# Hybrid mixer of two layers: one step of the attention behind each third of a token projection, and parts of three output tiles between the turnings and norms

## The chip, the cores and the metric

The kernel runs on one core of one Trainium2 chip. The metric is the device time of one launch in microseconds, here the median of three runs. The engines are named as in the profile: PE is TensorE (PEld its weight loads), DVE is VectorE, ACT is ScalarE, POOL is GpSimd and SP is SyncE, which issues most DMAs.

## The reference, cut to what matters

A first block of two layers (feed-forward, hybrid mixer, feed-forward) is followed by a second block with a gated delta net and a mixture of experts. The change lies in the hybrid mixer alone, which runs twice, once in each layer.

```
for l in range(DEPTH):            # DEPTH = 2
    x = x + 0.5 * swiglu_ffn(rms_norm(x, ffn1_norm_w[l]), ...)
    x = x + hybrid_mixer(rms_norm(x, mix_norm_w[l]), l, w_in[l], w_out[l], ...)
    x = x + 0.5 * swiglu_ffn(rms_norm(x, ffn2_norm_w[l]), ...)

# hybrid_mixer, h is [1, 512, 1024], w_in [1024, 3344], w_out [1024, 1024]
proj = h @ w_in
mq, mk, mv, mo, mi, mf, z, xbc, dt_raw, dq, dk, dv = jnp.split(proj, split_idx, axis=-1)
y_mlstm = jax.nn.sigmoid(mo) * rms_norm(mlstm(...), mlstm_norm_w)      # 256 columns
y = ssd_chunked(...) * jax.nn.silu(z)
y_ssm = rms_norm(y in 2 groups, ssm_norm_w)                            # 512 columns
# 4 heads, 4 blocks of 128 queries, causal: 16 (head, block) pairs
a = softmax(q1 k1 * scale + bias) - lam * softmax(q2 k2 * scale + bias)
o = rms_norm(a @ dv, subln_w) * (1.0 - lam_init)                       # 256 columns
return jnp.concatenate([y_mlstm, y_ssm, y_diff], axis=-1) @ w_out
```

## The kernel before, in words

All matmuls of the projections are made in three passes (`mm3`): weights and activations are each split into a rounded high part and a low rest, and high*high, high*low and low*high are added up. The high half of a weight tile is made by ACT (`split_act`, L414), the low half by DVE or, from the mixer's item 12 on, by POOL (`split_lo`, L191). Three such pairs of buffers are used in turn, so a tile can be split once the tile three before it is used up.

Class `Mixer` (from L1550) works through 34 items, each one half of a 1 MB block of weights. Items 0 to 25 are the input projections; 26 to 33 are the eight 128-row tiles of the output projection, whose sums stand in PSUM banks 4 to 7 in turn. An item of kind "fm" gives 128 features by 512 tokens. The items 20 to 25 are of kind "tok": 20 to 23 give z, 24 and 25 give the output gate mo. A tok item gives two tiles of 128 tokens by 256 columns, each the sum of 8 triples of 128x256 matmuls (24 matmuls), and an item of a pair uses the weights of both items of the pair.

Between the items stands other work. Every engine runs through the same list of steps, `steps` with `behind` (L1680 and L1735), and does its share of each step in that order, so this list is the order of the queue of each engine. In `behind`, the table `CUT` says how many of the steps behind an item come before the next item; the rest come after the first half of that next item ("suma", one of its two tiles).

The attention has the steps "diff" 0 to 18 for 16 pairs u of head and query block. The block's width is 128, 256, 384 or 512 keys, in turn. Step n does on

- PE (`diff_pe`, L1985): the product of probabilities and values for pair n-3, the two score products for pair n (32 rows deep, into banks 2 and 3), and the transposes of pair n-2 (L312). It waits for ACT's copies of the pairs before, and for DVE to have read banks 2 and 3 of pair n-1.
- DVE (`diff_dve`): for pair n-1 a reciprocal, a small product and the difference of the two softmax maps (L2047, L201), and then for pair n the two score maps with bias and row minimum (L2061), called L(n) below.
- ACT (`diff_act`): the scaled result of pair n-3 (L207), the copy of the transposes of pair n-2 (L2033), the two exponentials of pair n (L206).

Other steps: "mnorm" and "dnorm" are the norms of the mLSTM and the attention (0 to 3 are squares on POOL, 4 sums them on DVE, 5 to 8 scale on DVE), "zgate" is the gate of the SSM (tanh on ACT, products on DVE, then on POOL), "ssq", "sroot", "snorm" its norm, "mo" the mLSTM's gate on DVE; "turn" c transposes one of the eight 128-column tiles of the mixed result on PE, and "parts" c splits it into high (ACT, L2209) and low (DVE, L191). The output projection (`out_pe`, L1609) adds over the eight tiles in the order 2, 3, 0, 1, 4, 5, 6, 7, by triples of 128x512 matmuls; it calls position n in that order a place.

Before the change there are three diff steps per item from 21 to 24, two of them between the end of one item and the start of the next, and one between the item's two tiles. After item 25 come the rest of the steps, and the first output matmuls stand behind diff 18.

Of the kernel before, what the change touches and what calls it, by code (L numbers as in the profile page):

```python
# [1549 lines left out]
class Mixer(Dense):  # L1550
# [57 lines left out]

    def out_pe(self, e, j, places):  # L1609

        i = self.np + j
        hi, lo, _ = self.views(i)
        e.wait_ge(self.lower(i).at(("lo", i)))
        for n in places:
            c = self.order[n]
            e.wait_ge(self.V.at(("ylo", c)))
            p = mm3(e, self.k.bank[self.bank(i)][:, :], (hi[:, c, :], lo[:, c, :]), self.op(c), n == 0, n == 7)
        if places[-1] == 7:
            p.then_inc(*self.P.tick(("sum", i)))
# [29 lines left out]

    def halved(self, i):  # L1650

        return i > 20 or self.CUT.get(i - 1, 99) < len(list(self.behind(i - 1)))

    def blocks(self, i, name):
        if not self.halved(i):
# [19 lines left out]
            self.load_sp(e, i)  # L1675
        yield

    CUT = {7: 0, 13: 2, 14: 1, 15: 1, 16: 2, 17: 2, 18: 1, 21: 2, 22: 2, 23: 2, 24: 3}

    def behind(self, i):  # L1680

# [27 lines left out]
        if i == 19:  # L1709
            yield "droot", 0  # L1710
            for j in range(5):
                yield "mnorm", j
            yield "mroot", 0
        elif i == 20:
            for j in (0, 2, 1, 3):
                yield "dfin", j
            yield "diff", 0
            yield "diff", 1
        elif 20 < i < 25:
            yield "diff", 3 * (i - 21) + 3  # L1720
            if i == 24:
                yield "ssq", 1
            yield "diff", 3 * (i - 21) + 4
            yield "mnorm", i - 16
            if i == 24:
                yield "sroot", 0
            yield "diff", 3 * (i - 21) + 5
        if i in (21, 23):
            yield "zgate", i // 2 - 10
        elif i == 22:  # L1730
            yield "ssq", 0
        elif i == 24:
            yield "snorm", 0

    def steps(self):  # L1735
        yield "zero", 0
        yield from self.first()
        left = []
        for i in range(self.np):
            late = self.items[i].kind == "tok" and self.items[i].half  # L1740
            if not late and i != 2:
                yield from self.ahead(i)
            if left or i > 20:
                yield "suma", i
                yield from left
                if i == 21:
                    yield "diff", 2
            yield "sum", i
            if late:
                yield from self.ahead(i)  # L1750
            todo = list(self.behind(i))
            n = self.CUT.get(i, len(todo))
            yield from todo[:n]
            left = todo[n:]
        yield "diff", 15
        yield "turn", 2
        yield "turn", 3
        yield "mo", 0
        yield "diff", 16
        yield "parts", 2  # L1760
        yield "parts", 3
        yield "turn", 0
        yield "turn", 1
        yield "snorm", 1
        yield "diff", 17
        yield "dnorm", 0
        yield "dnorm", 1
        yield "parts", 0
        yield "parts", 1
        yield "turn", 4  # L1770
        yield "turn", 5
        yield "diff", 18
        yield "dnorm", 2
        yield "dnorm", 3
        yield "parts", 4
        yield "parts", 5
        yield "part", 0
        yield "part", 1
        for t in range(5):
            yield "dnorm", 4 + t  # L1780
        for c in (6, 7):
            yield "turn", c
            yield "parts", c
        for i in range(self.np, len(self.items)):
            yield from self.ahead(i)
            yield "sum", i

    def put(self, i):
# [37 lines left out]
    def pe(self, e):  # L1826
        k, P, S, V, K, B = self.k, self.P, self.S, self.V, self.k.K, self.k.bank
        for name, i in self.steps():
# [11 lines left out]
            elif name in ("sum", "suma") and i < self.np:  # L1840
                it = self.items[i]
                if it.kind == "fm":
                    for j in self.before_in(i, "fm"):
                        e.wait_ge(self.there(j))
                    self.fm_pe(e, i, B[self.bank(i)], 512, self.hp, lambda c: V.at(("h", c)), self.blocks(i, name))
                else:
                    for j in self.before_in(i, "tok"):
                        e.wait_ge(self.there(j))
# [1 line left out]
                        e.wait_ge(V.at(("Sd", 3, it.half)))  # L1850
                    tiles = (0, 1) if not self.halved(i) else (0,) if name == "suma" else (1,)
                    self.tok_pe(e, i, B[it.half], self.hp, lambda c: V.at(("h", c)), tiles)
            elif name == "part":
                self.out_pe(e, i, range(6))
            elif name == "sum":
                j = i - self.np
                if j >= 4:
                    e.wait_ge(V.at(("x", j - 4)))
                elif j >= 2:
                    e.wait_ge(S.at(("yd", 15)), S.at(("AT", 15)))  # L1860
                self.out_pe(e, j, range(6, 8) if j < 2 else range(8))
            elif name == "small":
                self.small_pe(e, B[6], self.l, 512, self.hp)
            elif name == "gates":
# [106 lines left out]
            elif name == "turn":  # L1971
# [9 lines left out]
                    p = k.tr(e, B[self.turn_bank(i)][:, t * 128:t * 128 + 128], self.y_of(t, i))  # L1981
                p.then_inc(*P.tick(("turn", i)))
            yield

    def diff_pe(self, e, n):  # L1985

# [77 lines left out]
    def act(self, e):  # L2064
        k, P, S, V, B = self.k, self.P, self.S, self.V, self.k.bank
        self.enter(e)
        for name, i in self.steps():
# [104 lines left out]
            elif name == "zgate":  # L2172
                e.wait_ge(S.at(("put", 21 + 2 * i, 0)), P.at(("dsum", 3)))
                for m in range(2):
                    if i:
                        e.wait_ge(V.at(("z", 0, m)))
                    act(e, v3(k.two[m], 2), self.zg(i, m), ACT.Tanh).then_inc(*S.tick(("ztanh", i, m)))
            elif name == "dnorm" and i == 4:
                e.wait_ge(V.at("drec2"))
                act(e, self.dms, self.dms, ACT.Sqrt).then_inc(*S.tick("drs2"))  # L2180
            elif name == "sA":
# [1415 lines left out]
```

## Time and profile before

| | us |
|---|---|
| median of 3 runs (3153.55 to 3157.95) | 3157.06 |
| the profiled execution | 3161.45 |
| its span, first to last instruction | 3159.6 |
| PE busy in the span | 2991.4 (95%) |
| DVE, ACT, POOL busy | 1654.1, 1064.8, 176.3 |

The stretch that the change touches is 591 to 689 us of the span in layer 0 and 1754 to 1847 us in layer 1, below called the first and the second mixer. Of a timeline, the first column is the start in us from the span's start, the second the time in us from the first start to the last end of the merged instructions, then engine, line, operation, tiles and shape, xcount, and in brackets the idle time before and what ended it.

### The profile page before, as it was taken

The numbers are of one execution on the slowest core, as the hardware profiler recorded it, in microseconds if no ns is written. First come the engines' busy times: TensorE is split into PE (matmuls) and PEld (weight loads), VectorE is DVE, ScalarE is ACT, GpSimd is POOL, SyncE is SP. The second block draws the span as 40 slices with busy tenths as digits, with TensorE's granted clock in tenths as the row PEclk, the third lists the DMA queues.
The fourth block names the chain that finished last, engine by engine and source line by source line (L and its number), as shares of the span: only waits on it lengthen the run. The fifth ranks groups of instructions, "written<-read, shape, count | busy, mean of one in ns | idle before, by whom it ended". The sixth has DMA issues, their size and how long they took to land.

```text
span 3159.6 us, 41603 instructions
## 1 busy us (share of the span) xinstructions
PE 2991.4 (95%) x17048; PEld 2327.1 (74%) x17048; DVE 1654.1 (52%) x3179; ACT 1064.8 (34%) x2151; POOL 176.3 (6%) x149
## 2 busy tenths in 40 slices
PE   8999999989999999999999999999999997988887
PEld 6888778878888888888888778888787986333333
DVE  6876774465655555555663565455654774112112
ACT  4222354453332343333453542222443542000002
POOL 0000002230000000000001220000001100000000
PEclk9999999989999999999999999999999988999999
DMA  5554411112223221222211113322211006999997
GB/s 218 194 187 173 161 66 42 45 62 94 94 104 107 97 93 69 80 81 71 103 54 41 41 67 108 106 94 80 84 67 55 2 19 251 411 421 421 421 421 324
DMA packets 66310, 444.40 MB, mean 141 GB/s; under 512 B 7492, under 2 KB 7748, under 8 KB 19656
## 3 DMA queue, kind: packets, MB, share of 16 engines
q1 hardware_dynamic: 62600, 428.89, 35.5%
q0 software_dynamic: 1696, 6.55, 0.6%
q10 hardware_dynamic: 1824, 6.29, 0.5%
q8 instruction: 135, 2.21, 0.3%
q14 instruction: 55, 0.45, 0.0%
HBM read 436.20 MB, written 5.51 MB: 140 GB/s over the span
## 4 chain that ended last, share of the span: by engine, by line
PE 74%; DVE 11%; DMA 7%; ACT 4%; SPq 3%; issue 1%; POOL 0%; ACTq 0%; DVEq 0%
PE ps L181 73%; DMA b<-in_eg 5%; DVE b L201 5%; DVE b L191 4%; SPq L155 3%; ACT b L207 2%; ACT b L414 1%; PE ps L312 1%; DVE b L725 1%; DMA b<-in_wu 1%; DVE b L196 0%; POOL b L191 0%; DMA b<-in_wd 0%; ACT L207 0%; DMA b<-in_wg 0%
## 5 line engine op out<-in xcount | busy, mean ns | idle before, releaser
L181 PE MATMUL ps<-b,b 128*128 128x512 f32 (+9 forms) x13750 | 2706.4, 385 | 123.1 <-DVE b L191 23.6
L181 PEld LDWEIGHTS ps<-b,b 128*128 128x128 f32 (+5 forms) x13750 | 2071.6, 183 | 723.4 <-issue 298.5
L191 DVE TENSOR_TENSOR b<-b,b 128x512 f32<-128x512 f32 (+8 forms) x710 | 611.7, 865 | 315.9 <-ACT b L414 206.4
L414 ACT CAST b<-b 128x1024 fp32r<-128x1024 f32 (+2 forms) x408 | 391.8, 962 | 391.5 <-PE ps L181 301.1
L191 DVE TENSOR_TENSOR b<-ps,b 128x64 f32<-128x64 f32 (+5 forms) x607 | 209.3, 359 | 248.7 <-PE ps L181 194.2
L181 PE MATMUL ps<-b 64*64 64x64 f32 (+10 forms) x2848 | 246.5, 275 | 15.8 <-DVE b L2061 6.0
L181 PEld LDWEIGHTS ps<-b 64*64 64x64 f32 (+3 forms) x2848 | 210.4, 159 | 48.7 <-issue 19.6
L207 ACT ACTIVATE b<-b 128x512 f32<-128x512 f32 (+7 forms) x288 | 153.0, 538 | 227.3 <-DVE b L201 182.8
L191 POOL TENSOR_TENSOR b<-b,b 128x1024 fp32r<-128x1024 f32 (+3 forms) x96 | 142.3, 1502 | 1322.5 <-ACT b L414 919.6
L191 DVE TENSOR_TENSOR b<-b,ps 128x512 f32<-128x512 f32 (+1 forms) x114 | 77.1, 678 | 237.0 <-PE ps L181 234.0
L201 DVE SCALAR_TENSOR_TENSOR b<-b,b 128x512 f32<-128x512 f32 (+7 forms) x300 | 176.8, 601 | 44.7 <-ACT b L207 40.2
L201 DVE SCALAR_TENSOR_TENSOR b<-ps,b 128x512 f32<-128x512 f32 (+1 forms) x216 | 117.4, 562 | 153.8 <-PE ps L181 127.5
L201 DVE SCALAR_TENSOR_TENSOR b<-ps,b,b 128x128 f32<-128x128 f32 (+3 forms) x164 | 83.5, 536 | 209.9 <-ACT b L207 114.7
L207 ACT ACTIVATE b<-b,b 128x128 f32<-128x128 f32 (+3 forms) x284 | 133.4, 504 | 168.8 <-DVE b L191 98.5
L1495 ACT CAST b<-b 128x512 fp32r<-128x512 f32 x88 | 54.5, 620 | 379.6 <-DVE b L191 379.6
L207 ACT ACTIVATE b<-ps 128x512 f32<-128x512 f32 (+5 forms) x114 | 48.6, 439 | 346.3 <-PE ps L181 344.9
L201 DVE SCALAR_TENSOR_TENSOR b<-b,b,b 128x512 fp32r<-128x512 f32 (+3 forms) x192 | 122.2, 655 | 21.7 <-ACT b L207 18.8
L207 ACT ACTIVATE b<-ps,b 128x128 f32<-128x128 f32 (+4 forms) x174 | 65.1, 408 | 143.6 <-PE ps L181 143.6
L312 PE MATMUL ps<-b,b 128*128 128x128 f32 (+1 forms) x450 | 73.2, 301 | 19.1 <-DVE b L201 8.2
L312 PEld LDWEIGHTS ps<-b,b 128*128 128x128 f32 (+1 forms) x450 | 54.3, 152 | 49.5 <-issue 23.6
L1061 ACT COPY b<-ps 128x128 f32<-128x128 f32 x240 | 59.7, 268 | 74.2 <-PE ps L181 65.1
L725 DVE CUSTOM_DVE_ANT_0 b<-b,b,b 128x1024 f32<-128x1024 f32 x64 | 80.5, 1277 | 0.0
(105 smaller groups left out, 524.9 us busy)
## 6 DMA issues: line engine op xcount, KB each, us to landing
b<-in_eg SPq DMA_DIRECT2D x64, 1024.0 KB, 27.0
b<-in_eu SPq DMA_DIRECT2D x64, 1024.0 KB, 26.4
b<-in_ed SPq DMA_DIRECT2D x64, 1024.0 KB, 26.9
b<-in_wg SPq DMA_DIRECT2D x44, 1024.0 KB, 4.8
b<-in_wu SPq DMA_DIRECT2D x44, 1024.0 KB, 4.8
b<-in_win SPq DMA_DIRECT2D x40, 1024.0 KB, 4.8
b<-in_wd SPq DMA_DIRECT2D x48, 768.0 KB, 4.3
b<-in_wmod SPq DMA_DIRECT2D x24, 1024.0 KB, 6.3
```

Source lines behind the costliest of these rows:

```text
L155: e.h.dma_start(self.slots[i][:, 0:w], src).then_inc(*self.landed[i].tick(n, 16))
L181: return e.h.matmul(out, l, r, start=start, stop=stop)
L191: return e.h.tensor_tensor(out, a, b, op)
L201: return e.h.scalar_tensor_tensor(out, a, s, b, op0, op1)
L207: return e.h.activation(out, a, f, bias=bias, scale=scale)
L312: return e.h.transpose(out, i, self.K["ident"][0:n, 0:n])
L414: e.h.copy(hi, src).then_inc(*self.S.tick(("hi", i)))
L725: p = e.h.tensor_tensor_reduce(self.tmp[:, 1024 * c:1024 * c + 1024], w, self.crow[:, 1024 * c:1024 * c + 1024], 0.5, k.col("bmod", i), AL ...
L1061: e.h.copy(self.LB[q][:, 0:128], B[:, 0:128]).then_inc(*S.tick((s, j, "L", lev + 1)))
L1495: e.h.copy(self.ahi[:, f - self.f0[grp], :], t).then_inc(*S.tick(("ahi", f)))
```

## The change

- Items 21 to 25 are cut into three pieces of their 16 triples (`THIRDS`: 4, 6 and 6 for the first item of a pair, 5, 6 and 5 for the second), computed by a new function `third_pe`. Behind each piece stands one diff step: 2, 3, 4 behind the pieces of item 21, and so on to 14, 15, 16 behind those of item 25. A table `LATE` puts the other steps behind them.
- After item 25 the order of turnings, parts and norms is another, and pieces of the output tiles 0, 1 and 2 (banks 4, 5, 6) stand between them: tile 0 places 0, 1 ahead of diff 17; tile 1 places 0, 1 behind diff 18; then places 4, 5 and 2, 3 of both; and places 0, 1, 4 of tile 2. The splits of items 27 and 28 come from these places too. The square root of dnorm on ACT has a step of its own, "dnroot", behind the parts 0 and 1.
- On POOL the products of the second zgate come ahead of the low half of item 26, and dnorm's squares 0 and 1 ahead of the low half of item 27.

```
     def out_pe(self, e, j, places):
+        if not places:
+            return
...
-        return i > 20 or self.CUT.get(i - 1, 99) < len(list(self.behind(i - 1)))
+        return self.CUT.get(i - 1, 99) < len(list(self.behind(i - 1)))
...
-    CUT = {7: 0, 13: 2, 14: 1, 15: 1, 16: 2, 17: 2, 18: 1, 21: 2, 22: 2, 23: 2, 24: 3}
+    CUT = {7: 0, 13: 2, 14: 1, 15: 1, 16: 2, 17: 2, 18: 1}
+    THIRDS = ((0, 4, 10, 16), (0, 5, 11, 16))
+    LATE = {21: ((), (), ()),
+            22: ((("mnorm", 5), ("zgate", 0)), (("mnorm", 6),), (("ssq", 0),)),
+            23: ((("mnorm", 7),), (("mnorm", 8),), (("zgate", 1),)),
+            24: ((), (("ssq", 1),), (("sroot", 0),)),
+            25: ((("snorm", 0),), (("turn", 2), ("turn", 3), ("parts", 2), ("parts", 3)), ())}
...
-        elif 20 < i < 25:
-            yield "diff", 3 * (i - 21) + 3
...
-            if left or i > 20:
+            if i > 20:
+                for m in range(3):
+                    yield ("third", (i, m)) if m < 2 else ("sum", i)
+                    if m == 2 and late and i < 25:
+                        yield from self.ahead(i)
+                    yield "diff", 3 * (i - 21) + 2 + m
+                    yield from self.LATE[i][m]
+                continue
+            if left:
                 yield "suma", i
                 yield from left
-                if i == 21:
-                    yield "diff", 2
...
-        yield "diff", 15
-        yield "turn", 2
-        yield "turn", 3
+        n = self.np
+        yield "snorm", 1
+        yield "part", (0, (0, 1))
         yield "mo", 0
-        yield "diff", 16
-        yield "parts", 2
-        yield "parts", 3
+        yield "dnorm", 0
+        yield "dnorm", 1
+        yield "split", n + 1
+        yield "diff", 17
+        yield "turn", 4
+        yield "turn", 5
+        yield "parts", 4
+        yield "diff", 18
         yield "turn", 0
         yield "turn", 1
-        yield "snorm", 1
-        yield "diff", 17
...
+        yield "parts", 5
+        yield "part", (1, (0, 1))
+        yield "dnorm", 2
+        yield "dnorm", 3
+        yield "part", (0, (4, 5))
+        yield "part", (1, (4, 5))
+        yield "dnorm", 4
         yield "parts", 0
         yield "parts", 1
...
-        yield "part", 0
-        yield "part", 1
-        for t in range(5):
-            yield "dnorm", 4 + t
+        yield "dnroot", 0
+        yield "part", (0, (2, 3))
+        yield "part", (1, (2, 3))
+        yield "split", n + 2
+        yield "part", (2, (0, 1, 4))
+        for t in range(4):
+            yield "dnorm", 5 + t
         for c in (6, 7):
             yield "turn", c
             yield "parts", c
...
             elif name == "part":
-                self.out_pe(e, i, range(6))
+                if i[0] == 2:
+                    e.wait_ge(S.at(("AT", 15)))
+                self.out_pe(e, *i)
...
+                self.out_pe(e, j, (6, 7) if j < 2 else (5, 2, 3, 6, 7) if j == 2 else range(8))
...
+    def third_pe(self, e, i, m):
+
+        half = self.items[i].half
+        if m == 0:
+            for j in self.before_in(i, "tok"):
+                e.wait_ge(self.there(j))
+        cut = self.THIRDS[half]
+        for n in range(cut[m], cut[m + 1]):
+            t, c = n // 8, n % 8
+            j = i - half + c // 4
+            hi, lo, _ = self.views(j)
+            e.wait_ge(self.lower(j).at(("lo", j)))
+            at = slice((2 * half + t) * 128, (2 * half + t) * 128 + 128)
+            p = mm3(e, self.k.bank[half][:, 256 * t:256 * t + 256], (self.hp(c)[0][:, at], self.hp(c)[1][:, at]),
+                    (hi[:, c % 4, :], lo[:, c % 4, :]), c == 0, c == 7)
+        if m == 2:
+            p.then_inc(*self.P.tick(("sum", i)))
...
-            elif name == "dnorm" and i == 4:
+            elif name == "dnroot":
```

PE, first mixer, inside item 21: b_122 is the work region of the mixer, b_54 the constants with the identity, b_123 to b_125 the high halves of the three weight buffers and b_126 to b_128 the low ones, b_129 and b_130 the high and low parts of h. Lines with + stand in the changed kernel alone.

```order
 L181 MATMUL ps<-b_126,b_129 128x256
 L181 MATMUL ps<-b_123,b_130 128x256
+L181 MATMUL ps<-b_122 128x64
+L181 MATMUL ps<-b_122 128x512 x2
+L312 MATMUL ps<-b_54,b_122 128x128 x2
 L181 MATMUL ps<-b_123,b_129 128x256
 L181 MATMUL ps<-b_126,b_129 128x256
```

Diff 3 (one value product, two score products 512 wide, two transposes) now stands inside item 21; before, it stood behind the whole item, and diff 4 came directly after it.

ACT, first mixer, at the end of item 21 (`128x2x256` is the copy of item 21's result, the CAST is the high half of item 23's weights):

```order
 L206 ACTIVATE b_122,b_118<-b_122,b_118 128x384 x2
+L207 ACTIVATE b_122<-ps,b_116 128x64
+L2061 COPY b_122<-ps 128x256
+L206 ACTIVATE b_122,b_116<-b_122,b_116 128x512 x2
 L207 ACTIVATE b_122<-ps 128x2x256
 L414 CAST b_123<-b_51 128x1024
-L207 ACTIVATE b_122<-ps,b_116 128x64
-L2033 COPY b_122<-ps 128x256
-L206 ACTIVATE b_122,b_116<-b_122,b_116 128x512 x2
```

ACT's share of diff 3 moved ahead of the copy of item 21 and of the split of item 23.

PE, first mixer, from diff 16 to the first output matmuls (b_147 and b_148 are the high and low parts of tile 2, b_149 and b_150 of tile 3). Before, with the turnings 2 and 3 in the x10 and 0, 1, 4 and 5 in the x11 and x12:

```order
L312 MATMUL ps<-b_54,b_122 128x128 x10
L181 MATMUL ps<-b_122 128x64 x2
L312 MATMUL ps<-b_54,b_122 128x128 x11
L181 MATMUL ps<-b_122 128x64 x3
L312 MATMUL ps<-b_54,b_122 128x128 x12
L181 MATMUL ps<-b_122 128x64 x4
L181 MATMUL ps<-b_147,b_123 128x512
```

In the changed kernel:

```order
L181 MATMUL ps<-b_125,b_130 128x256
L181 MATMUL ps<-b_122 128x64 x2
L312 MATMUL ps<-b_54,b_122 128x128 x3
L181 MATMUL ps<-b_147,b_123 128x512
L181 MATMUL ps<-b_148,b_123 128x512
L181 MATMUL ps<-b_147,b_126 128x512
L181 MATMUL ps<-b_149,b_123 128x512
L181 MATMUL ps<-b_150,b_123 128x512
L181 MATMUL ps<-b_149,b_126 128x512
L181 MATMUL ps<-b_122 128x64 x3
L312 MATMUL ps<-b_54,b_122 128x128 x12
L181 MATMUL ps<-b_122 128x64 x4
```

The last piece of item 25 and six output matmuls now stand between diff 15 and diff 17, where there were transposes and value products alone.

## Rows read from the trace of the kernel before

**Rows 1.** The page: busy time of each engine; ACT's high halves of weights (busy, mean ns).

```profile
PE 2991.4 (95%) x17048; PEld 2327.1 (74%) x17048; DVE 1654.1 (52%) x3179; ACT 1064.8 (34%) x2151; POOL 176.3 (6%) x149
...
L414 ACT CAST b<-b 128x1024 fp32r<-128x1024 f32 (+2 forms) x408 | 391.8, 962 | 391.5 <-PE ps L181 301.1
```

**Rows 2.** Waits of PE, 589 to 684 us: total us, times, longest us.

```profile
PE ps L312 <- DVE b L201: 4.1, 2, 2.8
PE ps L181 <- DVE b L2061: 3.0, 3, 1.3
PE ps L181 <- ACT b L2033: 2.8, 5, 0.7
PE ps L181 <- DVE b L191: 1.5, 1, 1.5
```

**Rows 3.** Waits of PE, 1752 to 1842 us, the row that differs.

```profile
PE ps L312 <- DVE b L201: 3.0, 2, 2.8
```

**Rows 4.** Stretches, first mixer: length, busy us of each engine, PEclk, DMA share, GB/s.

```profile
591.30:598.20 6.90, 6.90 (x54) 6.22 (x54) 4.25 (x17) 2.67 (x10) 0.00 (x0) 1.00 0.01 4
610.40:613.80 3.40, 2.03 (x9) 1.00 (x9) 3.34 (x6) 1.05 (x3) 2.14 (x2) 0.99 0.00 0
613.80:620.60 6.80, 6.80 (x27) 5.27 (x26) 4.12 (x12) 2.82 (x10) 0.00 (x0) 0.50 0.01 2
...
641.10:647.90 6.80, 6.41 (x28) 5.76 (x29) 3.89 (x19) 5.63 (x20) 0.00 (x0) 0.50 0.00 0
...
658.00:661.50 3.50, 1.12 (x11) 1.12 (x11) 3.43 (x7) 1.51 (x4) 2.04 (x3) 1.00 0.50 171
661.50:671.70 10.20, 8.88 (x35) 7.71 (x35) 6.85 (x12) 4.44 (x8) 1.23 (x2) 0.50 0.12 46
```

**Rows 5.** Stretches, second mixer, first and last of four.

```profile
1777.70:1781.10 3.40, 3.40 (x16) 3.05 (x16) 3.12 (x10) 2.04 (x6) 0.00 (x0) 0.50 0.01 2
...
1822.10:1825.50 3.40, 3.35 (x17) 3.35 (x18) 3.33 (x8) 0.17 (x1) 0.00 (x0) 0.51 0.67 280
```

**Rows 6.** Timeline of PE, first mixer.

```profile
591.28 3.12 PE L181 MATMUL ps<-b,b 128*128 128x256 f32 x24
...
616.16 5.04 PE L181 MATMUL ps<-b,b 128*128 128x256 f32 x24
...
648.44 1.85 PE L181 MATMUL ps<-b 128*128 128x64 f32 x12
...
680.56 3.02 PE L181 MATMUL ps<-b,b 128*128 128x512 f32 x12 [1.47 <-DVE b L191]
```

**Rows 7.** Timeline of DVE, first mixer: four starts of L2061, and products of L201.

```profile
599.64 0.69 DVE L2061 CUSTOM_DVE_ANT_0 b<-ps,b 128x512 f32<-128x512 f32 x1 [1.34 <-PE ps L181]
...
603.11 0.28 DVE L2061 CUSTOM_DVE_ANT_0 b<-ps,b 128x128 f32<-128x128 f32 x1
...
606.17 0.42 DVE L2061 CUSTOM_DVE_ANT_0 b<-ps,b 128x256 f32<-128x256 f32 x1 [1.01 <-PE ps L181]
...
610.30 2.52 DVE L201 SCALAR_TENSOR_TENSOR b<-b,b 128x1 f32<-128x1 f32 x2
612.74 0.54 DVE L2061 CUSTOM_DVE_ANT_0 b<-ps,b 128x384 f32<-128x384 f32 x1
...
634.23 0.69 DVE L2061 CUSTOM_DVE_ANT_0 b<-ps,b 128x512 f32<-128x512 f32 x1 [1.34 <-PE ps L181]
...
641.15 0.28 DVE L2061 CUSTOM_DVE_ANT_0 b<-ps,b 128x128 f32<-128x128 f32 x1
...
651.28 1.67 DVE L201 SCALAR_TENSOR_TENSOR b<-b,b,b 128x256 f32<-128x256 f32 x4
...
655.90 4.42 DVE L201 SCALAR_TENSOR_TENSOR b<-b 128x256 f32<-128x256 f32 x4
```

**Rows 8.** Timeline of POOL, first mixer.

```profile
609.67 2.87 POOL L191 TENSOR_TENSOR b<-b 128x512 f32<-128x512 f32 x2 [1.95 <-DVE b L201]
...
656.15 2.39 POOL L191 TENSOR_TENSOR b<-b,b 128x1024 fp32r<-128x1024 f32 x1 [15.47 <-ACT b L414]
```

More of the change, by code:

```diff
@@ L1718, in behind @@
             yield "diff", 1
-        elif 20 < i < 25:
-            yield "diff", 3 * (i - 21) + 3
[L1721 to L1733, printed above, removed]
     def steps(self):
@@ L1754, in steps @@
             left = todo[n:]
-        yield "diff", 15
-        yield "turn", 2
-        yield "turn", 3
+        n = self.np
+        yield "snorm", 1
+        yield "part", (0, (0, 1))
         yield "mo", 0
-        yield "diff", 16
-        yield "parts", 2
-        yield "parts", 3
+        yield "dnorm", 0
[6 more added lines that the diff above has]
+        yield "diff", 18
         yield "turn", 0
         yield "turn", 1
-        yield "snorm", 1
-        yield "diff", 17
-        yield "dnorm", 0
-        yield "dnorm", 1
+        yield "parts", 5
[5 more added lines that the diff above has]
+        yield "dnorm", 4
         yield "parts", 0
         yield "parts", 1
[L1770 to L1776, printed above, removed]
-        yield "part", 0
-        yield "part", 1
-        for t in range(5):
-            yield "dnorm", 4 + t
+        yield "dnroot", 0
[5 more added lines that the diff above has]
+            yield "dnorm", 5 + t
         for c in (6, 7):
@@ L1783, in steps @@
             yield "parts", c
-        for i in range(self.np, len(self.items)):
-            yield from self.ahead(i)
+        for i in range(n, len(self.items)):
+            if i > n:
+                yield from self.ahead(i)
             yield "sum", i
@@ L1845, in pe @@
                     self.fm_pe(e, i, B[self.bank(i)], 512, self.hp, lambda c: V.at(("h", c)), self.blocks(i, name))
+                elif i > 20:
+                    self.third_pe(e, i, 2)
                 else:
@@ L1852, in pe @@
                     self.tok_pe(e, i, B[it.half], self.hp, lambda c: V.at(("h", c)), tiles)
+            elif name == "third":
+                self.third_pe(e, *i)
             elif name == "part":
-                self.out_pe(e, i, range(6))
+                if i[0] == 2:
+                    e.wait_ge(S.at(("AT", 15)))
+                self.out_pe(e, *i)
             elif name == "sum":
@@ L1858, in pe @@
                     e.wait_ge(V.at(("x", j - 4)))
-                elif j >= 2:
-                    e.wait_ge(S.at(("yd", 15)), S.at(("AT", 15)))
-                self.out_pe(e, j, range(6, 8) if j < 2 else range(8))
+                elif j == 3:
+                    e.wait_ge(S.at(("yd", 15)))
+                self.out_pe(e, j, (6, 7) if j < 2 else (5, 2, 3, 6, 7) if j == 2 else range(8))
             elif name == "small":
```

## The prediction

> **What bounds the kernel now.** I read the page first, for which engine sets the pace [rows 1]: PE is busy for 95% of the span. Time can be won only where PE waits or runs slowly. Then PE's waits in the stretch that the change rearranges, first mixer [rows 2]: twelve waits in four rows, 4.1 + 3.0 + 2.8 + 1.5 = 11.4 us, all for DVE or ACT, so for the attention's steps and the parts. In the second mixer the same query repeats three of the four rows and has 3.0 in place of 4.1 [rows 3], so 10.3 us.
>
> Third, busy time and granted clock by stretch [rows 4]. The reader is to see pairs: in 610.40 to 613.80 us PE is busy for 2.03 of 3.40, and in the 6.80 us behind it the clock is 0.50, the 1.2 GHz level; in 658.00 to 661.50 it is busy for 1.12 of 3.50, and 10.20 us at 0.50 follow. So a lull is paid twice, first as a wait and then as slow matmuls. The stretches at 0.50 hold 6.80 + 6.41 + 8.88 = 22.1 us of PE work, which at 2.4 GHz takes half: 11.0 us lost. In the second mixer there are four stretches of 3.4 us at that level [rows 5], with 13.55 us of work: 6.8 us lost.
>
> The most that the change can win is therefore 11.4 + 11.0 = 22.4 us in the first mixer and 10.3 + 6.8 = 17.1 us in the second: **39.5 us**. The computing itself is neither more nor less: every matmul, copy and product stays.
>
> **Why the waits stand where they do.** DVE and ACT pass the attention's maps to and fro: L(n) on DVE, two exponentials on ACT, three small products on DVE, then L(n+1). From L(3) to L(4) that takes 603.11 - 599.64 = 3.47 us for the widest block [rows 7]. In the old order a tile of 24 matmuls, 3.12 us [rows 6], stands between some steps, and none between others; where none stands, PE has only its own part of a step, at most about 1.85 us without the transposes [rows 6], against up to 3.47. By width I put a step on PE at 1.3 to 1.9 us below; these are estimates from that row.
>
> **The change, part by part.**
>
> *One step behind each third.* Each step now has 12 to 18 matmuls ahead of it, at 3.12 / 24 = 0.13 us so 1.6 to 2.3 us, mean 2.1. With a step of 1.3 to 1.9 us of its own PE has some 3.5 to 4 us of work per step, against a loop of 3.47 or less. So the waits between neighbouring steps go. Each cut costs PE nothing that the rows show, since no instruction is added.
>
> Two waits do not go wholly, those behind zgate. From L(5) to L(6) the loop takes 612.74 - 606.17 = 6.57 us, and from L(11) to L(12) 641.15 - 634.23 = 6.92 [rows 7]. DVE's two small products take 2.52 us there [rows 7], while POOL runs its gate products for 2.87 us [rows 8]. PE cannot start the scores of the step after next before L is read. In the new order diff 7 waits for L(6), about 6.57 + 1.0 (its own two passes) = 7.6 us after L(5) began; PE has in that time the rest of diff 5 (0.7), a third of 18 (2.3), diff 6 (1.8), another third of 18 (2.3), together 7.1: 0.5 us left over, say 0.7. At the second zgate it stands between diff 10 and diff 11; 6.9 + 1.3 (L(11) is 512 wide) = 8.2 us against 0.3 + 1.6 (a third of 12) + 1.8 + 2.3 + 0.4 = 6.4: 1.8 us. So 2.5 us per mixer stay.
>
> *ACT and POOL in this stretch.* The copy of an item and the split of a weight half now stand behind ACT's exponentials rather than ahead of them, which helps the loop. The second piece of each first item of a pair needs the low half that POOL makes (2.39 us [rows 8]) behind ACT's copy and split (the split 0.96 [rows 1], the copy of half as many columns put at 0.6): 4.0 us after the pair before is summed, against 1.3 + 1.6 + 1.7 = 4.6 us of PE work in the new order. It is hidden with 0.6 us to spare; without that cover it would be paid three times per mixer. The products of the second zgate pass the low half of item 26 on POOL, which is needed only behind item 25, some 20 us later: nothing. SP's loads keep their order and are released by the same splits; none moves ahead of another.
>
> *The tail.* Three pieces of output tiles now lie between turnings. What they cover is DVE's work, which keeps its sum. Four products of 128x256 take 1.67 us there when POOL rests, and 4.42 us as "mo" beside POOL's split of 2.39 us [rows 7, 8]. Mo again meets that split (item 27), so its 4.4 us stay. PE's wait behind it was 2.8 us, the longest in rows 2. In the new order the turnings 0 and 1 wait for mo; six output matmuls of 3.02 / 12 = 0.25 us [rows 6] stand ahead, 1.5 us. That would leave 1.3, and nothing if DVE were done sooner; 2.8 at worst. I take 1.7, as mo itself now comes behind snorm and not ahead of it. Diff 17 waits for ACT, which now has the copy of item 25, its tanh and the split of item 27 ahead of it; the longest wait for ACT's copies so far was 0.7 [rows 2], and with a wait for parts 3 I take 1.0. At the end the turnings 6 and 7, their parts and the last places follow each other as before: the 1.47 us wait [rows 6] stays, with 0.5 more, since dnorm's products now run beside the split of item 28. Together 1.7 + 1.0 + 2.0 = 4.7 us per mixer.
>
> *The clock.* With waits of 1 to 2 us left at three or four places per mixer I take it that two lulls still drop the clock. The trace has such stretches of 3.4 us [rows 5] and 6.8 us [rows 4]; at half speed they cost 1.7 to 3.4 us each, so from 3.4 to 6.8 per mixer. I take 3.8, near the lower end, as the new order puts a dense piece into each lull before the tail.
>
> *Sum.* What stays is 2.5 + 4.7 + 3.8 = 11.0 us per mixer, 22 us in all, of 39.5. The gain is **17.5 us**. The profiled execution took 3161.45 us in all (its span is 3159.6), so the same execution changed would be at 3144. It stood 4.4 above the median of the runs, 3157.06; from that the forecast is **3140 us**. What comes behind a mixer starts earlier by the same amount, as PE hands on directly to the next stage.
>
> **A rule that speaks against it.** In 591.30 to 598.20 us a tile, a step and a tile follow each other, PE is busy for all 6.90 us, and the clock is 1.00 [rows 4]: mixing single tiles with steps did not lower it there. The Trainium skill (Perfetto Trace Analysis, Matmul Optimizations) says that TensorE scales its power with use and that matmuls should therefore run back to back in batches. By that rule thinner pieces could cost clock where whole tiles did not; by the row they cost nothing, and the sum above takes the row. What the rule would give is the second rival.
>
> **The rivals.**
>
> 1. *The loop between DVE and ACT becomes the bound.* The copy (0.6 us) and split (0.96) on ACT and POOL's holds on DVE's products (2.52 us for two, where snorm's take 1.67 for four [rows 7]) fall into the loop in every item, not at zgate alone. At about 1 us per step the loop would take 3.47 + 1 = 4.4 us against 3.85 for PE: 0.55 us x 13 steps = 7 us more that stays in each mixer. Gain 17.5 - 14 = 3.5: 3154 us. For it speaks that ACT is busy for 5.63 of 6.80 us in one of the stretches [rows 4]; against it that only the widest of four blocks has 3.47.
> 2. *Slower: the clock stays at 1.2 GHz through the stretch of the thirds.* A tile of 24 matmuls took 5.04 us at that level against 3.12 [rows 6], 1.92 more. For all 20 tiles of both mixers that is 38.4 us, against 11.0 + 6.8 = 17.8 us lost to the clock before and 7.3 us of waits saved (11.4 + 10.3 before, twice 7.2 after): 13 us slower, 3170 us. It decides from 25.1 / 1.92 = 13 of 20 tiles on. Against it speaks that each low stretch of rows 4 comes behind a lull, not behind mixed work.
> 3. *No change.* The waits come back elsewhere: the low halves of the weights late (0.6 us to spare at three places), the tail no shorter, since DVE has the same work there and mo is still beside POOL. Then the gain is the thirds' alone less 2 or 3 us at each such place, within 6 us: 3155 us.
>
> **How the numbers follow.** The forecast gets 0.70, a gain of more than 30 us 0.04, rival 1 0.13, rival 2 0.06, rival 3 0.07. The forecast's own range: if only 5 us stay per mixer (the last wait, mo's and one short lull) the gain is 29.5 and the time 3128; if all 17.8 us of slow clock stay beside 14.4 us of waits the gain is 7.3 and the time 3150. I widen to 3126 for lost estimates of single waits and to 3152 to take in part of rival 1. A measurement of this kernel can tell about 0.2%, 6.3 us, from no change. Faster by more than that are the forecast, the greater gain and a third of rival 1: 0.78. Slower: rival 2 and a little of the others, 0.07. The rest, 0.15, is the same.
>
> **What would show it.** In the changed profile each of the rows of waits for L2061 (now L2089) and L2033 (now L2061) should shrink, to about 2.5 us per mixer, at diff 7 and diff 12; the stretch from diff 2 to diff 15 should be some 7 us shorter; the wait of the turnings 0 and 1 for mo should stand at about 1.7 us and the last one before the places 6 and 7 at 1.5 to 2. Stretches at 0.50 should be fewer and behind these waits. It is wrong if PE waits at most steps for L (rival 1), if the clock is at 0.50 while PE is always busy (rival 2), or if PE waits for POOL's low halves (rival 3).

## The result and the profile after

The changed kernel takes 3151.82 us (median of 12 runs, 3145.69 to 3156.83); the kernel before, on the same chips, 3157.46 (12 runs). The ratio of after to before is 0.9975 [0.9967, 0.9983]: 7.9 us less, with an interval of 5.4 to 10.4 us. It is faster, by less than half of the 17.5 us forecast. The median lies just inside the forecast's range, which ended at 3152, at the end that was widened for part of rival 1: that is luck, as the account below shows. The profiled execution is the shortest of the twelve, 3145.69 us (span 3143.9), so I compare stretches inside it and not its whole time.

The page of the changed kernel, busy times, to be read against [rows 1]:

```profile
PE 2979.7 (95%) x17048; PEld 2318.2 (74%) x17048; DVE 1669.8 (53%) x3179; ACT 1064.7 (34%) x2151; POOL 177.4 (6%) x149
```

PE has the same 17048 matmuls and is busy 11.7 us less; DVE has the same 3179 instructions and is busy 15.7 us more. PE runs at a better clock, and something makes DVE's instructions last longer.

Whole mixers of the changed kernel, from diff 0 to the end of the fourth output tile (length, busy us of each engine, PEclk, DMA share, GB/s); the last five lines are short stretches: the first holds the wait ahead of diff 7, the other four follow a wait each:

```profile
587.20:685.00 97.80, 87.67 (x556) 73.59 (x553) 69.66 (x166) 57.75 (x150) 28.63 (x16) 0.95 0.13 44
1741.30:1839.00 97.70, 87.60 (x556) 73.17 (x553) 69.49 (x166) 57.89 (x150) 28.34 (x16) 0.95 0.12 44
...
609.00:612.30 3.30, 1.43 (x4) 0.58 (x4) 3.17 (x8) 1.45 (x5) 1.06 (x1) 1.00 0.00 0
612.30:615.70 3.40, 3.40 (x17) 3.29 (x17) 2.32 (x9) 2.71 (x9) 0.00 (x0) 0.54 0.02 5
632.80:636.20 3.40, 3.40 (x16) 3.18 (x17) 1.70 (x8) 2.60 (x11) 0.91 (x1) 0.53 0.02 5
656.70:660.10 3.40, 3.40 (x18) 3.40 (x19) 2.27 (x5) 0.64 (x2) 0.36 (x1) 0.53 0.77 267
1786.60:1793.40 6.80, 6.67 (x31) 6.22 (x29) 2.49 (x12) 4.90 (x19) 1.19 (x1) 0.51 0.01 2
```

The same stretches of work in the kernel before:

```profile
589.30:694.50 105.20, 93.63 (x555) 77.53 (x552) 65.68 (x167) 58.68 (x150) 28.54 (x17) 0.89 0.12 41
1752.30:1852.60 100.30, 89.87 (x556) 74.98 (x553) 65.38 (x167) 58.72 (x150) 28.75 (x17) 0.93 0.12 43
```

So the two mixers take 205.5 - 195.5 = 10.0 us less. Of these 5.96 + 2.27 = 8.2 us are PE's busy time, that is clock, and only 1.8 us are waiting: idle PE was 11.57 + 10.43 = 22.0 us and is 10.13 + 10.10 = 20.2 us. DVE is busy 139.15 - 131.06 = 8.1 us more. The low stretches of [rows 4] and [rows 5] have shrunk to 10.2 us per mixer. **The waits, which the change set out to fill, are nearly all still there**, in other places.

Waits of PE in the changed kernel, 589 to 690 us (total us, times, longest us), against [rows 2]; the second mixer gives the same four rows from 1743 to 1850 us:

```profile
PE ps L181 <- DVE b L2089: 3.5, 2, 2.0
PE ps L312 <- DVE b L201: 2.6, 1, 2.6
PE ps L181 <- DVE b L191: 2.4, 2, 1.5
PE ps L181 <- POOL b L191: 0.8, 1, 0.8
```

Where they stand, in PE's timeline of the changed kernel (start, us, in brackets the idle time before):

```profile
606.25 2.40 PE L181 MATMUL ps<-b,b 128*128 128x256 f32 x18
608.49 0.33 PE L181 MATMUL ps<-b 128*128 128x64 f32 x2
610.88 1.60 PE L181 MATMUL ps<-b 32*128 32x512 f32 x4 [2.05 <-DVE b L2089]
612.66 3.50 PE L181 MATMUL ps<-b,b 128*128 128x256 f32 x15
...
632.16 1.20 PE L181 MATMUL ps<-b 32*128 32x128 f32 x4 [1.42 <-DVE b L2089]
633.84 3.54 PE L181 MATMUL ps<-b,b 128*128 128x256 f32 x18
...
651.00 1.63 PE L181 MATMUL ps<-b,b 128*128 128x512 f32 x6 [0.90 <-DVE b L191]
...
656.65 1.75 PE L312 MATMUL ps<-b,b 128*128 128x128 f32 x8 [2.57 <-DVE b L201]
...
672.38 6.40 PE L181 MATMUL ps<-b,b 128*128 128x512 f32 x27 [1.47 <-DVE b L191]
```

The eleven waits of [rows 2] (the prediction's "twelve" is one too many) have become seven: the six in these four rows, and 0.66 us ahead of diff 1, just before this window, which the change leaves as it was. The thirds hide the loop between the steps everywhere but ahead of diff 7 (2.05) and diff 12 (1.42). A piece of 18 matmuls takes 2.40 us ahead of the first and 3.54 behind the second: the matmuls behind a lull run at 1.2 GHz, and the short windows above show it.

What held DVE ahead of diff 7, in DVE's timeline of the changed kernel:

```profile
599.12 0.28 DVE L2089 CUSTOM_DVE_ANT_0 b<-ps,b 128x128 f32<-128x128 f32 x1
...
601.00 3.37 DVE L201 SCALAR_TENSOR_TENSOR b<-b,b 128x1 f32<-128x1 f32 x2
604.30 0.41 DVE L2089 CUSTOM_DVE_ANT_0 b<-ps,b 128x256 f32<-128x256 f32 x1
...
607.80 2.54 DVE L201 SCALAR_TENSOR_TENSOR b<-b,b 128x1 f32<-128x1 f32 x2
610.27 0.54 DVE L2089 CUSTOM_DVE_ANT_0 b<-ps,b 128x384 f32<-128x384 f32 x1
...
628.80 2.70 DVE L201 SCALAR_TENSOR_TENSOR b<-b,b 128x1 f32<-128x1 f32 x2
...
652.49 4.11 DVE L201 SCALAR_TENSOR_TENSOR b<-b,b,b 128x256 f32<-128x256 f32 x4
...
656.51 1.84 DVE L201 SCALAR_TENSOR_TENSOR b<-b 128x256 f32<-128x256 f32 x4
```

and in POOL's:

```profile
599.49 4.74 POOL L191 TENSOR_TENSOR b<-b,b 128x1024 fp32r<-128x1024 f32 x2 [14.52 <-ACT b L414]
607.17 2.90 POOL L191 TENSOR_TENSOR b<-b 128x512 f32<-128x512 f32 x2 [2.94 <-DVE b L201]
...
628.16 2.91 POOL L191 TENSOR_TENSOR b<-b 128x512 f32<-128x512 f32 x2 [0.91 <-DVE b L201]
...
653.72 2.58 POOL L191 TENSOR_TENSOR b<-b,b 128x1024 fp32r<-128x1024 f32 x1 [0.69 <-ACT b L414]
```

Each long group of DVE's products ends 0.1 to 0.4 us behind a POOL instruction: the pair of 3.37 us at 604.37, POOL's two low halves at 604.23; the pair of 2.54 at 610.34, the gate products at 610.07; the pair of 2.70 at 631.50, the second gate products at 631.07; snorm's four of 4.11 at 656.60, the low half of item 27 at 656.30. The second mixer repeats them (3.37, 2.54, 2.69 and 4.11 us). Below, "POOL holds a product" means this. The two low halves are those of items 23 and 24. In the kernel before they stood apart:

```profile
600.02 2.37 POOL L191 TENSOR_TENSOR b<-b,b 128x1024 fp32r<-128x1024 f32 x1 [11.43 <-ACT b L414]
605.33 2.38 POOL L191 TENSOR_TENSOR b<-b,b 128x1024 fp32r<-128x1024 f32 x1 [2.94 <-ACT b L414]
```

The thirds have put them directly behind each other, 4.74 us, and ahead of the first zgate's hold.

### The profile page after: what moved, and what is told of

It reads as the page before. It is cut to its first block, busy times and chain, and to the rows that moved or that the text cites. A ratio compares the mean times of both kernels' runs of the same rounds, so it can differ in the third digit from the quotient of the medians.

```text
span 3143.9 us, 41605 instructions
## 1 busy us (share of the span) xinstructions
PE 2979.7 (95%) x17048; PEld 2318.2 (74%) x17048; DVE 1669.8 (53%) x3179; ACT 1064.7 (34%) x2151; POOL 177.4 (6%) x149
## 4 chain that ended last, share of the span: by engine, by line
PE 74%; DVE 11%; DMA 7%; ACT 5%; SPq 3%; issue 1%; POOL 0%; ACTq 0%; DVEq 0%
PE ps L181 72%; DMA b<-in_eg 5%; DVE b L201 5%; DVE b L191 4%; SPq L155 3%; ACT b L207 2%; PE ps L312 1%; ACT b L414 1%; DVE b L725 1%; ACT b L206 1%; DMA b<-in_wu 0%; DVE b L196 0%; DMA h_scratch<-b 0%; POOL b L191 0%; DVE b L2089 0%
## 5 line engine op out<-in xcount | busy, mean ns | idle before, releaser
L191 DVE TENSOR_TENSOR b<-b,b 128x512 f32<-128x512 f32 (+8 forms) x710 | 620.6, 877 | 312.5 <-ACT b L414 207.2
L201 DVE SCALAR_TENSOR_TENSOR b<-b,b 128x512 f32<-128x512 f32 (+7 forms) x300 | 183.2, 622 | 41.7 <-ACT b L207 37.3
L201 DVE SCALAR_TENSOR_TENSOR b<-ps,b 128x512 f32<-128x512 f32 (+1 forms) x216 | 117.5, 562 | 153.5 <-PE ps L181 127.2
L201 DVE SCALAR_TENSOR_TENSOR b<-ps,b,b 128x128 f32<-128x128 f32 (+3 forms) x164 | 83.6, 536 | 208.5 <-ACT b L207 114.8
L201 DVE SCALAR_TENSOR_TENSOR b<-b,b,b 128x512 fp32r<-128x512 f32 (+3 forms) x192 | 128.7, 689 | 22.1 <-ACT b L207 19.2
```

The costliest lines, as they stand in the source:

```text
L191: return e.h.tensor_tensor(out, a, b, op)
L201: return e.h.scalar_tensor_tensor(out, a, s, b, op0, op1)
```

## The experiments

My theory after this result: POOL holds DVE's products, at three places (low halves 23 and 24, gate products, low half 27 beside snorm), so the loop comes late and each lull costs slow matmuls too. Its rivals: the thirds or the tail alone bring the gain and the other half does harm; the loop is too long by itself, whatever POOL does; thin pieces cost clock. Each of the ten kernels below was timed at least five times. Ratios are to the kernel before, which had a median of 3159.71 us beside the first four, 3160.61 beside the next four and 3162.82 beside the last two.

**One half of the change at a time.** The thirds with the old tail:

```
-        yield "snorm", 1
-        yield "part", (0, (0, 1))
         yield "mo", 0
...
+        yield "part", (0, range(6))
+        yield "part", (1, range(6))
...
-                self.out_pe(e, j, (6, 7) if j < 2 else (5, 2, 3, 6, 7) if j == 2 else range(8))
+                self.out_pe(e, j, range(6, 8) if j < 2 else range(8))
```

> The thirds alone: items 21 to 25 as in the changed kernel, and behind item 25 the old order of turnings, norms and parts (both first output tiles whole, behind diff 18; split of item 27 behind item 25). My theory: the stretch of the thirds gave about half of the gain. In the profiles it went from 66.6 to 62.0 us in the first mixer and from 65.4 to 63.5 in the second, so 4 to 7 us less than the kernel before, with two waits for L2089 of 3.5 us in all per mixer, as in the changed kernel. Rival (the tail made the gain, the thirds only moved the waits): within 2 us of the kernel before.

and the old stretch (two tiles per item, the old CUT) with the new tail:

```
-    LATE = {21: ((), (), ()),
...
+    CUT = {7: 0, 13: 2, 14: 1, 15: 1, 16: 2, 17: 2, 18: 1, 21: 2, 22: 2, 23: 2, 24: 3}
...
+        yield "diff", 15
+        yield "turn", 2
+        yield "turn", 3
```

> The tail alone: items 21 to 25 in halves with the old order of steps, and behind item 25 diff 15, turnings and parts 2 and 3, diff 16, and then the new order with pieces of three output tiles between. My theory: 2 to 4 us less than the kernel before, as the tail went from 33.1 to 30.4 and from 29.5 to 28.9 us in the profiles. Rival (the tail needs the thirds ahead of it): no gain, or up to 3 us slower, since diff 15 and 16 have no dense piece any more.

Measured: the thirds alone 3157.85 us, 0.9989 [0.9979, 1.0]; the tail alone 3159.55 us, 1.0003 [0.9994, 1.0012]. The first is about 3.5 us, less than I had expected and with an interval that reaches to nothing; the second is nothing, as its rival said. With the thirds alone the attention comes to its end sooner and then stands before the old tail, with a single wait twice as long as the longest before:

```profile
611.66 2.55 PE L181 MATMUL ps<-b 32*128 32x512 f32 x4 [2.05 <-DVE b L2081]
...
658.00 1.97 PE L312 MATMUL ps<-b,b 128*128 128x128 f32 x8 [5.55 <-DVE b L201]
```

That is PE's timeline of the kernel with the thirds alone: the 2.05 us ahead of diff 7 are there without the new tail, so they belong to the thirds. Neither half alone pays much; 3.5 and about nothing are less than the 7.9 us of both.

**POOL's holds, one at a time.** In the changed kernel, POOL's gate products wait until DVE has made the next L:

```
                     e.wait_ge(V.at(("z", i, m)), V.at(("skip", 7)))
+                    if m == 0:
+                        e.wait_ge(V.at(("L", 11 if i else 6, 1)))
                     tt(e, y, y, z, ALU.mult).then_inc(*G.tick(("gated", i, m)))
```

> The changed kernel with one wait more on POOL: the products of zgate 0 start only once L(6) is made, those of zgate 1 once L(11) is made, so that they can't hold DVE's small products of the step (2.54 and 2.70 us there). My theory (POOL's use of the same memory ports as DVE keeps the two waits): the two products fall to about 1 us, the waits for L2089 go from 3.5 us to under 1.5 per mixer, and the kernel is 3 to 6 us faster than the changed one. Rival (the loop of DVE and ACT is too slow by itself): the products fall, but the waits stay above 2.5 us and the time within 2 us of the changed kernel.

The split of item 24 behind diff 6, so that its low half does not stand directly behind that of item 23. The high half on ACT moves with it:

```
-            22: ((("mnorm", 5), ("zgate", 0)), (("mnorm", 6),), (("ssq", 0),)),
+            22: ((("mnorm", 5), ("zgate", 0)), (("split", 24), ("mnorm", 6)), (("ssq", 0),)),
...
-            if not late and i != 2:
+            if not late and i not in (2, 22):
```

> The changed kernel with the split of item 24 (ACT's high half, POOL's low half) behind diff 6 rather than ahead of item 22's first piece, so that POOL's low halves of items 23 and 24 don't follow each other (4.74 us without a break, over which DVE's two products of diff 5 took 3.37 us). My theory: that row falls to 1.5 us or less, the wait at diff 7 from 2.05 to under 0.5, and the kernel is 1 to 4 us faster than the changed one; the wait at diff 12 stays at 1.4. Rival (zgate's products alone make the wait at diff 7): it stays at 1.5 or more.

The low half of item 27 only when mo has been made:

```
             if name == "split":
+                if i == 27:
+                    e.wait_ge(V.at(("mnorm", 3)))
                 self.split_pool(e, i)
```

> The changed kernel with one wait more on POOL: the low half of item 27 starts only once mo has made its four products, so that it can't hold snorm's products on DVE (4.11 us for four, where they take 1.67 without POOL). My theory: snorm's row falls to about 2 us, the wait of the turnings 4 and 5 (2.57 us in both mixers) to under 0.7, the low half still comes in time for the output piece that needs it, and the kernel is 3 to 6 us faster than the changed one. Rival (DVE's work, not POOL's hold, sets the tail): the wait moves to the turnings 0 and 1 or to dnorm's end, and the time stays within 2 us of the changed kernel.

Measured: 3139.99 us, 0.994 [0.9926, 0.9953] with the gate products later; 3140.63 us, 0.9938 [0.9924, 0.9951] with the low half of 24 moved; 3148.99 us, 0.9969 [0.9957, 0.998] with that of 27 moved. Each of the first two wins another 11 us or so over the changed kernel's 0.9975, more than I expected; the third's interval overlaps that of the changed kernel.

DVE's timeline of the kernel with the later gate products:

```profile
599.11 3.37 DVE L201 SCALAR_TENSOR_TENSOR b<-b,b 128x1 f32<-128x1 f32 x2
...
605.91 0.74 DVE L201 SCALAR_TENSOR_TENSOR b<-b,b 128x1 f32<-128x1 f32 x2
```

and its PE:

```profile
607.18 1.60 PE L181 MATMUL ps<-b 32*128 32x512 f32 x4 [0.25 <-DVE b L2089]
611.85 1.09 PE L181 MATMUL ps<-b 32*128 32x128 f32 x4 [0.51 <-DVE b L2089]
```

The low halves still hold their pair for 3.37 us, but the pair behind zgate takes 0.74 in place of 2.54, and the 2.05 us ahead of diff 7 are 0.25. The second line of PE is diff 8, where 0.51 us are new; at diff 12 no wait is left. PE is idle for 7.42 us of its first mixer (93.40 long, busy for 85.98). In the kernel with the low half of 24 moved it is the other way round, in DVE's timeline:

```profile
601.88 1.26 DVE L201 SCALAR_TENSOR_TENSOR b<-b,b 128x1 f32<-128x1 f32 x2
...
606.86 2.56 DVE L201 SCALAR_TENSOR_TENSOR b<-b,b 128x1 f32<-128x1 f32 x2
```

and PE's:

```profile
609.95 1.60 PE L181 MATMUL ps<-b 32*128 32x512 f32 x4 [0.24 <-DVE b L2089]
629.72 1.10 PE L181 MATMUL ps<-b 32*128 32x128 f32 x4 [1.41 <-DVE b L2089]
```

Here the hold of the gate products stays (2.56), that of the low halves is 1.26 in place of 3.37, and the wait ahead of diff 7 goes all the same. That ACT's high half moved too was not tested apart; but in the changed kernel ACT stood idle for 1.72 us, waiting for DVE's L(5), before its next exponentials (at 604.75 us), so its split was not what the loop waited for. So either hold alone is covered by a third; it is the two in a row that PE feels. Its first mixer is 92.90 us, busy for 84.60: against the changed kernel 1.8 us less waiting and 3.1 us less busy. Ahead of diff 12, where nothing was moved, 1.41 us stay, but no low stretch follows here, while one of 3.4 us followed the 1.42 us of the changed kernel. In this kernel's second mixer the same 1.41 us were followed by 3.4 us at 0.50 (1783.45 to 1786.85 us), so the length of the wait alone does not decide it.

PE in the kernel with the low half of 27 moved:

```profile
655.80 1.09 PE L312 MATMUL ps<-b,b 128*128 128x128 f32 x8 [0.48 <-DVE b L201]
...
659.58 9.14 PE L181 MATMUL ps<-b,b 128*128 128x512 f32 x39 [0.97 <-POOL b L191]
```

The 2.57 us ahead of the turnings become 0.48, so POOL was the cause; but 0.97 us come back as a wait for the low half itself, as the rival said, and its profiled second mixer had 10.2 + 6.8 = 17.0 us of low clock. Alone it brings little.

**Together.** All three edits, and the two without the low half of 24:

> The changed kernel with all three edits: zgate's products on POOL behind L(6) and L(11), the split of item 24 behind diff 6, and the low half of item 27 behind mo. If the three holds are separate causes, their gains add up where they don't cure the same wait: the waits at diff 7 (2.05 us), diff 12 (1.42) and the turnings (2.57) are all under 0.7, two or three stretches at the 1.2 GHz level go in each mixer, and the kernel is 12 to 18 us faster than the changed one, 20 to 26 us faster than the kernel before. Rival (the cures get in each other's way on POOL): a new wait for a low half of POOL, and no better than one of the edits alone (11 us faster than the changed kernel).

> Two of the three edits: zgate's products on POOL behind L(6) and L(11), and the low half of item 27 behind mo; the split of item 24 stays where the changed kernel has it. By my theory the split of item 24 matters no more once zgate's products are out of the way (the wait at diff 7 fell to 0.25 us by either edit alone), so this is within 2 us of the kernel with all three. Rival (both are needed): 3 us or more slower than that one.

Measured: 3139.33 us, 0.9933 [0.992, 0.9947], and 3137.32 us, 0.9931 [0.9917, 0.9945]. The second has the lowest time of this study, 21.8 us below the kernel before and clearly below the changed one; its interval overlaps those of the three edits together and of the gate products or the low half of 24 alone, so these four can't be told apart. All three edits won some 21 us, the low end of what I had expected, and are no better than two: in their trace, where the gate products and the low half of 24 both wait, these come in one block on POOL (609.73 to 614.82 us) and hold the next pair of products for 3.78 us, and PE waits 1.55 ahead of diff 8: the cures do get in each other's way on POOL. The mixers of the kernel with two edits:

```profile
587.00:678.20 91.20, 84.12 (x551) 69.31 (x552) 66.70 (x166) 57.19 (x150) 27.59 (x16) 1.00 0.14 47
1737.00:1828.30 91.30, 84.21 (x556) 69.40 (x552) 66.66 (x166) 57.19 (x150) 27.59 (x16) 1.00 0.14 47
```

Both run at 1.00, the 2.4 GHz level, throughout, and are 97.8 - 91.2 = 6.6 and 6.4 us shorter than in the changed kernel: idle PE is 7.1 us in each and no wait is above 1.5. This is one execution of five, of which the longest took 2.9 us more.

**The clock by itself.** The changed kernel with more work: 16 and 11 matmuls of 128x256 into a free bank, which nobody reads, ahead of the scores of diff 7 and diff 12. No wait is taken away; they fill it.

```
             e.wait_ge(V.at(("dqk", h // 2)), V.at(("dqk", 2 + h // 2)))
+            if n in (7, 12):
+                e.wait_ge(S.at(("put", 17, 0)))
+                for _ in range(16 if n == 7 else 11):
+                    mm(e, B[4][:, 0:256], self.hp(0)[0][:, 0:128], self.hp(1)[0][:, 0:256])
```

> The changed kernel with work that nobody reads: 16 matmuls of 128x256 (about 1.9 us) ahead of the scores of diff 7, and 11 (1.3 us) ahead of those of diff 12, into a PSUM bank that is free there, so that PE works where it would wait 2.05 and 1.42 us. My theory (a lull is paid twice, as the wait and as matmuls at 1.2 GHz behind it): the waits there fall under 0.3 us, the stretches at 0.50 behind them go (3.4 us each in the first mixer), and though PE has 3.2 us more to do per mixer the kernel is 3 to 7 us faster than the changed one. Rival (the clock falls for another reason): the low stretches stay, and the time is the same or up to 2 us longer.

Measured: 3145.36 us, 0.9954 [0.994, 0.9967], some 6.6 us less than the changed kernel with 27 x 0.13 = 3.5 us more matmul work in each mixer. The windows of this kernel behind the two places:

```profile
611.80:615.20 3.40, 3.40 (x31) 3.21 (x30) 2.35 (x8) 2.71 (x10) 0.00 (x0) 1.00 0.00 0
633.40:636.80 3.40, 3.40 (x29) 3.00 (x29) 1.80 (x9) 3.40 (x15) 0.00 (x0) 1.00 0.00 0
```

Where the changed kernel made 17 and 16 matmuls at about half the clock in 3.40 us, this one makes 31 and 29 at full clock; only the low stretch of the tail is left, 6.8 us behind the wait of 2.56. The first mixer takes 95.90 us in place of 97.8. So the second price of a lull, the slow matmuls behind it, is shown apart from the first; its size is known only roughly, as the intervals of the two kernels touch at 0.9967.

**The gate edit without the rest.** On the kernel before (with L(12), where its second zgate stands), and on the thirds with the old tail:

```
+                    if m == 0:
+                        e.wait_ge(V.at(("L", 12 if i else 6, 1)))
```

> The kernel before with the wait on POOL alone: the products of zgate 0 start only once L(6) is made, those of zgate 1 once L(12) is made; order and everything else as before. My theory (zgate's hold makes waits in both kernels, and the thirds are worth something of their own once it is gone): the waits at diff 7 (1.01 us) and diff 13 (1.31) fall under 0.5 and the low stretches behind them go, 4 to 9 us faster than the kernel before, so still 10 us or more behind the changed kernel with the same edit. Rival (the holds were all that mattered): 15 us or more faster than the kernel before.

> The thirds alone with the old tail, and zgate's products on POOL behind L(6) and L(11). Compared with the changed kernel with the same wait (the new tail) it tells what the tail is worth when the holds ahead of it are gone; compared with the thirds alone, what the hold costs there. My theory: 8 to 13 us faster than the thirds alone, and 4 to 8 us slower than the changed kernel with the same edit, as the old tail keeps its wait of 5.55 us per mixer behind mo and the low clock behind that. Rival (the tail gives nothing by itself): as fast as that kernel.

Measured: 3150.42 us, 0.996 [0.9946, 0.9974], and 3148.02 us, 0.9955 [0.9941, 0.9968]. One wait on POOL, with nothing rearranged, wins 12.6 us. That is more than I expected, and by the ratios no less than the whole change (0.9975; the intervals just overlap). Of PE's waits for L2061 in the kernel before, 3.0 us in three, one is left in each mixer:

```profile
PE ps L181 <- DVE b L2061: 0.7, 1, 0.7
```

Not all low stretches went, though I had expected it: 10.2 us are left in the first mixer, where there were 23.8, but 17.0 in the second, where there were 13.6. So how much of the 12.6 us is clock stays open. By the ratios, with this wait in place the thirds add 1.6 us (0.996 to 0.9955), the new tail 4.7 more (to 0.994), the moved low half of 27 another 2.8 (to 0.9931); each of these steps alone lies within the intervals. In the kernel with the thirds and the gate edit the wait before the old tail is 5.88 us: what the thirds win in the stretch the old tail seems to lose, until it is rearranged too.

## Why the prediction was wrong, step by step

**The bound holds.** It was 39.5 us of waits and slow clock. What stays in the changed kernel is, per mixer, 10.1 us of idle PE and half of 10.2 us at low clock, 5.1: together 15.2, twice 30.4. 39.5 - 30.4 = 9.1 us, and the mixers became 10.0 us shorter. So the gain was missed in "what stays": I had 11.0 per mixer, and the difference of 4.2 us, twice, is the 8 us missing. Of each 4.2 us, 2.9 are waits (10.1 against 2.5 + 4.7) and 1.3 clock (5.1 against 3.8).

**The thirds hide the neighbouring steps: right, but worth less than put.** The waits for L2061 and L2033, eight before, are three: the 0.66 us ahead of diff 1, which was not to change, and those at diff 7 and diff 12. And every piece between them that does not follow a lull runs at full clock. But from diff 0 to diff 16 PE took 66.6 and 65.4 us before and 62.0 and 63.5 after, so 4.6 and 1.9 us less, where the prediction looked for some 7.

**The step that failed is "ACT and POOL in this stretch".** It asked of POOL's low halves only whether they come late for PE ("hidden with 0.6 us to spare"), and they do not: PE's one wait for POOL is at the end, 0.8 us. It did not ask what they do to DVE while they run, though the same text counted that hold for the gate products and for mo. Nor did it follow POOL's queue to see that two low halves now stand next to each other. From L(4) to L(5) the loop was taken as 3.47 us at most; it took 604.30 - 599.12 = 5.18 (L(4) began at 599.12). With zgate's hold right behind it, the wait at diff 7 was 2.05 us, against 0.7 in the sum, and 3.4 us at the lower clock followed it. Undoing either hold takes it to 0.25 and 0.24. Rival 1 had named this hold, but as something that falls on every item's loop.

**The other terms.** Diff 12: 1.42 against 1.8, and its cause, the second zgate, was right. The tail's last wait with what follows: 1.47 + 0.81 against 2.0; a wait for parts 0.90 against 1.0: both right in size. The turnings: 2.57 against 1.7, and for another reason than given. I let mo meet the low half of item 27 again and the turnings 0 and 1 wait for it. In the new order snorm meets it (4.11 us in place of 1.67 [rows 7]), mo runs free (1.84 in place of 4.42), and the turnings 4 and 5 wait. Clock: 5.1 against 3.8 per mixer; in the first mixer three lulls were followed by a low stretch, where two had been put.

**The subtraction.** The profiled execution before stood 4.4 us above its median and had 23.8 us of low clock in its first mixer and 13.6 in its second, where the changed kernel has 10.2 in each. I counted the gain in that execution and took it from the median. That the low stretches vary so between two copies of the same mixer was a sign that part of that gain is chance.

**The rule on batches.** The Trainium skill (Perfetto Trace Analysis, Matmul Optimizations) wants matmuls back to back in batches. Thin pieces did not cost clock: in the kernel with two edits they run at 1.00 throughout. Lulls did; in that sense of the rule the trace agrees, and rival 2 did not come.

## What to carry to other kernels

When an order is changed, follow the queue of every engine that shares something with the loop, and ask of each moved step whom it slows while it runs, not only whether its result is in time. Two holds that are each covered can be felt when they come in a row, and one wait that moves such work out of the loop may win as much as rearranging the loop. Judge a rearrangement of two neighbouring stretches as a whole: here either half alone brought little or nothing, and the first alone left a longer wait ahead of the second.

## What the runs showed of the hardware

A product of DVE that reads two operands from SBUF and starts while a POOL product runs lasts until that POOL instruction is done, wherever the traces were read for it: pairs that take 0.61, 0.74 and 0.87 us by themselves became 3.37, 2.54 and 2.70, and 1.67 us for four became 4.11. The Trainium skill (GPSIMD Engine Reference, Specifications) says that POOL shares its SBUF interfaces with VectorE, with contention for instructions of two SBUF inputs; the trace agrees. One POOL instruction holds one product at a time: of the pair of 3.37 us the first ended at 601.88, where the first low half ended (601.87), and the second, begun at 601.92, at 604.37, behind the second low half (604.23). So two low halves in a row cost the pair twice, where in the kernel with that of 24 moved a single one held only the first. L(n), which reads one operand from PSUM, isn't held: in the kernel before it took its 0.42 us at 606.17 us [rows 7], inside a POOL low half (605.33 to 607.71).

What decides whether a lull drops the clock stays open: 1.42 us ahead of diff 12 were followed by a low stretch in the changed kernel, 1.41 us at the same place were not in the first mixer with the low half of 24 moved, and were in its second. In the changed kernel the 2.57 us ahead of the turnings were followed by one in the first mixer alone. Each low stretch shown here stands behind a lull, and unread work that filled two of them made the kernel faster.
